# Prompt attention on one core: the sum of the probabilities taken by the value product, and the division put behind it

## What was changed

Each head's values get 32 columns of ones beside their 64 (`VW` = 96), so the value product gives 96 output rows: 64 of unnormalised output, and 32 that all hold the sum of the probabilities of each query. The exponential no longer sums its rows, and VectorE no longer scales the probabilities: the transposes wait for the exponential itself. ScalarE copies the 96 x 128 result to one of two buffers (`kept`), and VectorE, two query tiles later, inverts the 32 rows of sums twice into 64 partitions (`sums_inv`) and multiplies. The values are kept in two tiles a head, copied by two instructions of GpSimd instead of one, and the ones are set once at the start of the stage.

```diff
--- before.py
+++ after.py
@@ -883,16 +883,20 @@
     pt = [low.take(f"probsT{i}", [P, 4, P], F32) for i in range(2)]
     mask, ident_half = low.take("causal_mask", [P, P], BF16), low.take("ident_bf16", [P, P], BF16)
     qh, kh = low.take("q_head", [P, NT, QK], F32), ar.take("k_head", [P, NT, QK], F32)
-    mx, nb, rs, ri = (low.take(n, [P, NT], F32) for n in ("row_max", "neg_max", "row_sum", "row_inv"))
+    mx, nb = (low.take(n, [P, NT], F32) for n in ("row_max", "neg_max"))
     probs = [ar.take(f"probs{i}", [P, TQ], F32) for i in range(2)]
-    vh = [a.take(f"v_head{i}", [P, NT, VH], F32) for i, a in enumerate((ar, lora))]
+    VW, V_LOW = VH + VH // 2, 6
+    v_low = [a.take(f"v_head_low{i}", [P, V_LOW, VW], F32) for i, a in enumerate((ar, lora))]
+    v_high = [lora.take(f"v_head_high{i}", [P, NT - V_LOW, VW], F32) for i in range(2)]
+    kept = [lora.take(f"summed_values{i}", [P, P], F32) for i in range(2)]
+    sums_inv = lora.take("sums_inv", [VH, P], F32)
     q_hi, q_lo, k_hi, k_lo = ([lora.take(f"{n}{i}", [P, TQ], F32R) for i in range(2)] for n in ("q_hi", "q_lo", "k_hi", "k_lo"))
 
 
     LEAD = 4
     s = {n: sem(n) for n in (
         "ready gain_done q_head_ready k_head_ready v_head_ready unit_transposed unit_hi_done unit_lo_done scored "
-        "maxed biased exped inverted normed p_transposed p_copied pv_done out_copied").split()}
+        "maxed biased exped inverted normed p_transposed p_copied pv_done out_copied ones_set").split()}
 
 
     UNITS = [[(True, 0, 4, 0)], [(True, 4, 4, 0)], [(False, 0, 4, 0)], [(False, 4, 4, 0)], [(True, 8, 1, 0), (False, 8, 1, 1)]]
@@ -936,6 +940,11 @@
             nc.gpsimd.affine_select(out=mask[:, :], in_=mask[:, :], compare_op=ALU.is_ge, fill=MASKED, base=0,
                                     pattern=[[-1, P]], channel_multiplier=1).then_inc(s["ready"], 1)
             nc.gpsimd.tensor_copy(ident_half[:, :], ident[:, :]).then_inc(s["ready"], 1)
+
+            for i in range(2):
+                nc.gpsimd.memset(v_low[i][:, :, VH:VW], 1.0).then_inc(s["ones_set"], 1)
+                nc.gpsimd.memset(v_high[i][:, :, VH:VW], 1.0).then_inc(s["ones_set"], 1)
+            pool.wait_ge(s["ones_set"], 4)
 
             def prepare(n, par):
                 scale = lambda r, c: r[:, :, ds(n, 1)].broadcast_to([P, NT, c])
@@ -946,7 +955,8 @@
                 nc.gpsimd.tensor_mul(kh[:, :, NOPE:QK], g.kpe_tok[:, :, :], scale(g.rk, ROPE)).then_inc(s["k_head_ready"], 1)
                 if not isinstance(n, int) or n > 1:
                     pool.wait_ge(s["pv_done"], LEAD + n * NCH - NCH)
-                nc.gpsimd.tensor_copy(vh[par][:, :, :], g.v_tok[:, :, ds(n * VH, VH)]).then_inc(s["v_head_ready"], 1)
+                nc.gpsimd.tensor_copy(v_low[par][:, :, 0:VH], g.v_tok[:, 0:V_LOW, ds(n * VH, VH)]).then_inc(s["v_head_ready"], 1)
+                nc.gpsimd.tensor_copy(v_high[par][:, :, 0:VH], g.v_tok[:, V_LOW:NT, ds(n * VH, VH)]).then_inc(s["v_head_ready"], 1)
 
             def head(n, par, first, last):
                 if first:
@@ -979,13 +989,12 @@
                 act.wait_ge(s["biased"], n * NT + (t + 1))
                 act.wait_ge(s["p_transposed"], LEAD + n * NCH + before(t - 1))
                 act.activation(probs[(par + t) % 2][:, 0:m].rearrange("p (a b) -> p a b", a=pieces), scores(t), ACT.Exp,
-                               bias=nb[:, t:t + 1], scale=SCALE, accum_out=rs[:, t:t + 1]).then_inc(s["exped"], 1)
+                               bias=nb[:, t:t + 1], scale=SCALE).then_inc(s["exped"], 1)
 
             def keep_output(n, par, t):
                 act.wait_ge(s["pv_done"], LEAD + n * NCH + before(t + 1))
-                w = min(P, TP - t * P)
-                act.copy(g.attnT[VH * par:VH * par + VH, ds(n // 2, 1), t * P:t * P + w]
-                                      .rearrange("p o t -> p (o t)"), banks[0:VH, 7, 0:w]).then_inc(s["out_copied"], 1)
+                act.wait_ge(s["normed"], LEAD + n * NT + t - 1)
+                act.copy(kept[(par + t) % 2][0:VW, :], banks[0:VW, 7, 0:P]).then_inc(s["out_copied"], 1)
 
             def head(n, par, first, last):
                 if first:
@@ -1018,6 +1027,7 @@
         @block.vector
         def _(v):
             v.sem_inc(s["unit_lo_done"], LEAD)
+            v.sem_inc(s["normed"], LEAD)
             nc.vector.tensor_mul(g.gg[:, :], g.gcol[:, G_QN:G_QN + 1], g.gcol[:, G_KN:G_KN + 1]).then_inc(s["gain_done"], 1)
             v.wait_ge(s["gain_done"], 1)
 
@@ -1045,6 +1055,17 @@
                 v.wait_ge(s["maxed"], n * NT + (t + 1))
                 nc.vector.tensor_scalar(nb[:, t:t + 1], mx[:, t:t + 1], -SCALE, None, ALU.mult).then_inc(s["biased"], 1)
 
+            def normalise(n, par, t):
+                w = min(P, TP - t * P)
+                o = kept[(par + t) % 2]
+                v.wait_ge(s["out_copied"], LEAD + n * NT + (t + 1))
+                v.wait_ge(s["normed"], LEAD + n * NT + t)
+                for a in (0, VH // 2):
+                    nc.vector.reciprocal(sums_inv[a:a + VH // 2, 0:w], o[VH:VW, 0:w]).then_inc(s["inverted"], 1)
+                v.wait_ge(s["inverted"], (n * NT + t) * 2 + 2)
+                nc.vector.tensor_mul(g.attnT[VH * par:VH * par + VH, ds(n // 2, 1), t * P:t * P + w]
+                                     .rearrange("p o t -> p (o t)"), o[0:VH, 0:w], sums_inv[:, 0:w]).then_inc(s["normed"], 1)
+
             def head(n, par, first, last):
                 if first:
                     for u in range(NU):
@@ -1052,17 +1073,19 @@
                     maxima(0, 0, 0)
                     maxima(0, 0, 1)
                 for t in range(NT):
-                    v.wait_ge(s["exped"], LEAD + n * NT + (t + 1))
-                    nc.vector.reciprocal(ri[:, t:t + 1], rs[:, t:t + 1]).then_inc(s["inverted"], 1)
-                    v.wait_ge(s["inverted"], n * NT + (t + 1))
-                    pr = probs[(par + t) % 2][:, 0:(t + 1) * P]
-                    nc.vector.tensor_scalar(pr, pr, ri[:, t:t + 1], None, ALU.mult).then_inc(s["normed"], 1)
+                    if t >= 2:
+                        normalise(n, par, t - 2)
+                    elif not first:
+                        normalise(n - 1, 1 - par, NT - 2 + t)
                     if t + 2 < NT:
                         maxima(n, par, t + 2)
                     elif not last:
                         maxima(n + 1, 1 - par, t + 2 - NT)
                     if not last and 1 <= t <= NU:
                         split_lo(n + 1, 1 - par, t - 1)
+                if last:
+                    normalise(n, par, NT - 2)
+                    normalise(n, par, NT - 1)
 
             heads(v, head)
 
@@ -1101,18 +1124,20 @@
                 if j == 0:
                     pe.wait_ge(s["out_copied"], LEAD + n * NT + t)
                 for x in range(m):
-                    mm = pe.matmul(banks[0:VH, 7, 0:P], vh[par][:, j + x, :], pt[(par + c) % 2][:, x, :],
+                    v = v_low[par][:, j + x, :] if j + x < V_LOW else v_high[par][:, j + x - V_LOW, :]
+                    mm = pe.matmul(banks[0:VW, 7, 0:P], v, pt[(par + c) % 2][:, x, :],
                                    start=j + x == 0, stop=j + x == t)
                 mm.then_inc(s["pv_done"], 1)
 
             def head(n, par, first, last):
                 if first:
                     pe.wait_ge(s["ready"], 3)
+                    pe.wait_ge(s["ones_set"], 4)
                     for u in range(NU):
                         transpose_unit(0, u, u)
                     score(0, 0, 0)
                     score(0, 0, 1)
-                pe.wait_ge(s["v_head_ready"], n + 1)
+                pe.wait_ge(s["v_head_ready"], n * 2 + 2)
                 c, behind = 0, None
                 for t in range(NT):
                     if t + 2 < NT:
@@ -1121,7 +1146,7 @@
                         score(n + 1, 1 - par, t + 2 - NT)
                     if not last and 1 <= t <= NU:
                         transpose_unit(n + 1, t - 1)
-                    pe.wait_ge(s["normed"], n * NT + (t + 1))
+                    pe.wait_ge(s["exped"], LEAD + n * NT + (t + 1))
                     for j, m in chunks(t):
                         pe.wait_ge(s["p_copied"], LEAD + n * NCH + c)
                         for x in range(m):
```

## What the kernel has to compute

```python
def _prompt_attention(q, k, v):
    ...
    def block(args):
        qblk, i = args
        qpos = i * Q_BLOCK + jnp.arange(Q_BLOCK)
        s = jnp.einsum('bqhd,bkhd->bhqk', qblk, k).astype(jnp.float32) * ATTN_SCALE
        s = jnp.where(kpos[None, :] <= qpos[:, None], s, -jnp.inf)
        p = jax.nn.softmax(s, axis=-1).astype(v.dtype)
        return jnp.einsum('bhqk,bkhd->bqhd', p, v)
```

## Where the time went without the edit

| | before |
|---|---|
| median of 3 runs | 2230.85 us (2229.38 to 2235.08) |
| span of the profiled execution | 2234.7 us |
| TensorE matmul busy, whole span | 2081.9 us (93%) |
| VectorE busy, whole span | 939.4 us (42%) |
| ScalarE busy, whole span | 796.7 us (36%) |
| first and last instruction of prompt attention | 381.68 us and 644.77 us |

### Its profile

The page is one execution under the profiler, slowest core; times in us unless marked ns, Lnnn a source line. Parts: engine busy times, 40 slices in busy tenths (PEclk is TensorE's granted clock), DMA queues, the critical chain, the costliest instruction groups (busy, mean ns, idle before and its releaser), DMA issues. The chain is left out here.

```text
span 2234.7 us, 37940 instructions
## 1 busy us (share of the span) xinstructions
PE 2081.9 (93%) x13252; PEld 1903.0 (85%) x13252; DVE 939.4 (42%) x1647; ACT 796.7 (36%) x1690; POOL 435.9 (20%) x392
## 2 busy tenths in 40 slices
PE   6999647999978999999999969799999999999998
PEld 5999536777757888888888849599999999999998
DVE  5111464665535666666666671341222122122222
ACT  5100223565645555555555631231211112122121
POOL 3222344101000000000000042232222222222211
PEclk8999869999988999999999969799999999999999
DMA  4211010000012222222222011102021120211202
GB/s 122 48 47 38 22 44 1 1 1 0 0 54 62 65 64 62 63 63 63 62 63 63 17 38 38 47 6 71 20 57 47 33 70 15 60 46 29 75 11 94
DMA packets 180303, 99.49 MB, mean 45 GB/s; under 512 B 52100, under 2 KB 177122, under 8 KB 180244
## 3 DMA queue, kind: packets, MB, share of 16 engines
q1 hardware_dynamic: 180070, 98.41, 16.0%
q10 hardware_dynamic: 174, 0.30, 0.1%
HBM read 93.07 MB, written 5.60 MB: 44 GB/s over the span
## 5 line engine op out<-in xcount | busy, mean ns | idle before, releaser
L1629 PE MATMUL banks<-comb_hi,pageT_hi 128*128 128x272 f32 x1024 | 233.6, 309 | 0.0
L1524 DVE TENSOR_REDUCE k_sums<-k_sq 128x8 f32<-128x512 f32 x256 | 174.1, 680 | 91.5 <-ACT k_sq L1357 91.5
L1629 PE MATMUL banks<-comb_hi,pageT_lo 128*128 128x272 f32 x1024 | 212.5, 290 | 0.0
L1629 PE MATMUL banks<-comb_lo,pageT_hi 128*128 128x272 f32 x1024 | 211.4, 288 | 0.0
L1357 ACT ACTIVATE k_sq<-banks 128x512 f32<-128x512 f32 x256 | 151.9, 593 | 141.2 <-PE banks L1629 138.6
L1921 DVE TENSOR_TENSOR xT<-xT,banks 128x1074 f32<-128x1074 f32 x64 | 81.5, 1274 | 277.5 <-PE banks L240 277.5
L1911 DVE TENSOR_TENSOR relu_squared<-relu 128x1074 f32<-128x1074 f32 x32 | 40.9, 1278 | 307.2 <-ACT relu L1825 307.2
L240 PE MATMUL banks<-a_hi,w_down_hi 128*128 128x358 f32 x768 | 168.2, 327 | 0.0
L240 PE MATMUL banks<-a_hi,w_down_lo 128*128 128x358 f32 x768 | 167.7, 326 | 0.0
L240 PE MATMUL banks<-a_lo,w_down_hi 128*128 128x358 f32 x768 | 167.6, 326 | 0.0
L1825 ACT ACTIVATE relu<-banks 128x1074 f32<-128x1074 f32 x32 | 34.2, 1068 | 362.4 <-PE banks L240 354.1
(11 more groups left out here) (359 smaller groups left out, 4120.0 us busy)
## 6 DMA issues: line engine op xcount, KB each, us to landing
page_latents<-in_cache_kv_latent SPq DMA_DIRECT2D x256, 128.0 KB, 2.0
w_up_raw<-in_w_up SPq DMA_DIRECT2D x32, 512.0 KB, 4.3
w_down_raw<-in_w_down SPq DMA_DIRECT2D x64, 256.0 KB, 2.9
w_in_raw<-in_w_in SPq DMA_DIRECT2D x17, 512.0 KB, 3.8
page_ropes<-in_cache_k_rope SPq DMA_DIRECT2D x256, 16.0 KB, 1.7
w_o_raw<-in_w_o SPq DMA_DIRECT2D x8, 512.0 KB, 3.9
out_y_prompt<-y_tile SPq DMA_DIRECT2D x8, 512.0 KB, 3.1
x_tile<-in_x_prompt SPq DMA_DIRECT2D x7, 512.0 KB, 10.3
```

Of the source, the lines that this page charges most:

```text
L1524: nc.vector.tensor_reduce(ksum[par][:, j, :], sq[j % 2][:, :].rearrange("p (h c) -> p h c", h=H), AX_X, ALU.add)\
L1629: mm = pe.matmul(banks[:, 2 * (j % 2) + half, 0:WC], x[j % AHEAD][:, k, :], w[par][:, k, half, :], start=k == 0 and a == 0, stop=k == KL - ...
```

## A guess before measuring

The prediction took TensorE to bound prompt attention, and VectorE's added work to delay it: 18 us for seven heads, plus 1.5 us for the ends, less 2, about +17 us. Predicted 2248 us, range 2235 to 2264.

## On the chip

The edit cost 0.64% of the run time.

The changed kernel takes 2247.98 us (median of 4 runs, 2246.7 to 2250.52), the kernel before 2232.12 us beside it. The ratio is 1.0064, with a 95% interval of 1.0046 to 1.0082: slower by about 16 us, or 10 to 18 us by the interval.

The account below looks back on a forecast made before the run.

Parts of the forecast that it names:

- No cost from 96 weight columns in place of 64: In the value product on TensorE: the same 128 columns are streamed, so the wider weights were expected to cost nothing.
- The price of a reciprocal: On VectorE, in the new normalisation: 6.3 ns an element, so an estimated 0.94 us for 128 elements a partition.
- VectorE's work of about 30 us a head: With two reciprocals and a multiply a query tile, VectorE's work fills about 30 of the head's 31 us, unevenly spread.
- Where it would hurt: Step 2 of a head: VectorE's 3.9 us against TensorE's 2.8 delay the split; the next transposes start over 1 us late.
- VectorE's lag: In prompt attention's heads: VectorE's late work costs 2.6 us a head, 18 us for seven; long last steps let it catch up.
- the ends: Setting the ones at the start of the stage and the last normalisation at its end: 1.5 us together.
- The give-back of 2 us: Scaling of probabilities and ScalarE's row sums removed: hardly waited for, so only 2 us come back over the stage.
- The strongest way to the other side: Not slower: long steps' slack absorbs VectorE's lag, ScalarE's shorter exponential brings 5 us: 2226 us; chances same 0.11, faster 0.05.

## Review

### Why the prediction had the time right, and where it was wrong

The prediction gave 2248 us, and the changed kernel took 2247.98 us. Two of its terms were each wrong by about 20 us, in opposite directions, and the errors cancelled: that the number came out is luck.

**Main cause.** The change does two things. It puts two reciprocals of 32 x 128 behind each query tile, 942 ns each; replaced by copies, the changed kernel took 2213.6 us beside 2236.2 for the kernel before, so over the copies they cost about 38 us (34 us by the length of prompt attention in the profiled executions). They cost so much because VectorE's work for a head, 30.6 busy us, then exceeds the 28.9 us that TensorE needs. And it widens the value product from 64 to 96 columns, which frees TensorE's weight loads of gaps of 0.17 us at the switches between that product and the wider ones around it; that alone, in the kernel before, was worth 24 us (2212.1 against 2236.2 us; 22.4 us in prompt attention). Together they leave about 16 us lost, of which 11.3 show in prompt attention (264.1 us before, 275.4 after).

**"No cost from 96 weight columns in place of 64": the step that failed.** It cost nothing, but it gained 24 us. The gaps stood in the trace of before (13.1 us of idle time in 180 us before the weight loads of the value product, 7.7 before the scores' and 4.7 before the transposes', with no other engine to blame), and the prediction read TensorE's busy time instead: 58.5 us in 60, and from that a bound of 6 us (6.5, worked out over the 263 us of the stage) on all that the stage could save. A matmul's end is modelled and runs over a gap, so a busy TensorE still had some 2.6 us a head to give: a head took 31.5 us with 64 columns and 28.9 or 28.8 us with 96 or 65. The idle time of the weight loads shows such gaps, the busy time of the matmuls doesn't; it overstates them a little, as about 3.4 us a head of it went with 96 columns and 2.6 us came back as time. The Trainium skill, "TensorEngine Tiling (Array Packing)", Key Properties, says that changing the tiling mode drains TensorE, and it lists 128x64 as a mode of its own.
**The price of a reciprocal: right.** Estimated at 0.94 us from two other sizes, measured at 942 ns. So was VectorE's work of about 30 us a head: 54.8 busy us in 60, over a head of 33.5 us, are 30.6 us.

**Where it would hurt: right in kind.** The prediction had the next head's transposes start over 1 us late in an early step of a head, because VectorE's split of the ones before stands behind the normalisation; the trace has them wait 1.67 us for it in that step. But it took the loss for one of uneven steps, which a slack in the long steps would end. With the normalisation behind the maxima and the split, the same work in another order, the kernel took 2251.9 us, no less, though there the output copy waited for the multiply instead. VectorE's list as a whole is too long: in the changed kernel it is busy for 91% of the heads' time, and of the 15.5 us left in 180 only 1.7 are put down to another engine.

**VectorE's lag, the second term that was mis-sized.** The prediction gave 18 us for the heads and 1.5 us for the ends. The ends fit: the stage's first steps took 0.75 to 1.0 us more, with the memsets of the ones in front of the first head, and the last multiply ends 0.75 us after the last copy. The rest was counted from a head of 31.5 us, as if TensorE needed that long. From the 28.9 us that TensorE needs once the gaps are gone, VectorE's 33.5 us are 4.6 us a head, and over the whole kernel 40 us lie between the wide product alone (2212.1 us beside 2236.2) and the change (16 us above the kernel before), or 34 us in prompt attention. About 1 us a head of it is no reciprocal: VectorE's multiply met GpSimd's preparation of the next head and took 1.0 to 1.5 us in place of 0.28. With copies in place of both reciprocals it never did, and its longest took 0.29 us. The fallen clock is small: heads at a mean clock of 0.95 took 33.4 to 33.8 us, heads at 1.00 33.3 us.

**The give-back of 2 us** for the scaling and the row sums can't be seen as a term of its own. The changed kernel without reciprocals and the kernel before with the wide product alone differ by 1.5 us (2213.6 and 2212.1 us), which is within their spreads (0.3 us in prompt attention), so moving the scaling behind the product was worth about nothing by itself, with the two copies and the multiply counted in.

**The strongest way to the other side**, a slack that absorbs VectorE's lag, did not happen, and its 2226 us left out the gain from the width as well. One reciprocal and a copy in place of two reciprocals took 2221.9 us, 14 us faster than before. The second reciprocal costs about 30 us and the first 8 (24 and 10 in prompt attention). With one, VectorE's busy time a head is 24.4 us, below the 28.9 us that TensorE needs; the second brings it to 30.6 us, above them.

**The two effects don't add.** In the changed kernel with a product of 64 columns the time was 2255.2 us, by the ratios to the kernel before only about 5 us more than with 96 (8.6 us in prompt attention): where TensorE waits for VectorE anyway, a gap costs little. The same 96 columns are worth 24 us where TensorE is the bound.

### What to carry to other kernels

Before you call TensorE full, read the idle time of its weight loads by group: short gaps that no other engine ends, at each switch between products of different width, can be time. Here they stood around a product of 64 output rows, and one more output row removed them. Before you put an elementwise division behind a product, price it by its elements per partition and not by its rows, and add it to that engine's list for a whole period. When a change brings two effects, time each alone: a sum that fits the total doesn't show that its terms do. When kernels differ by a few microseconds in one stage, compare the length of that stage as well.

### What the runs showed of the hardware

- VectorE's reciprocal goes by the elements of a partition: 155 ns for 1, 543 ns for 64, 942 ns for 128, 2387 ns for 358, about 6.3 ns an element on top of about 0.14 us, whether 32, 96 or 128 partitions take part. A copy of 32 x 128 took 284 ns out of the output buffer (`kept`) and 244 ns out of `sums_inv`.
- VectorE's multiply of 64 x 128, with both inputs in SBUF, took 1.30, 1.52, 1.26 and 1.00 us where it met GpSimd's preparation of a head, in four heads in a row, and 0.28 us nearly everywhere else:

```profile
479.31 1.65 POOL L952 TENSOR_TENSOR q_head<-q_tokens,q_scale 128x864 f32 x1 [17.05 <-PE banks L1105]
479.58 1.52 DVE L1066 TENSOR_TENSOR attnT<-summed_values,sums_inv 64x128 f32 x1
```

  It ends 0.14 us after the GpSimd instruction, in each of the four. The Trainium skill, "SBUF — State Buffer", Who interferes with whom, has a tensor_tensor with both inputs in SBUF contend with GpSimd's reads; the trace agrees. It is about 1 us in such a head. With one reciprocal a tile the two met only twice and briefly (0.68 and 0.56 us), with none not at all; no run took it away with both reciprocals in place.
- TensorE's granted clock fell to 1.2 GHz in the heads of the changed kernel, after pauses. In four stretches of one head:

```profile
500.00:504.00 4.00, 2.33 (x19) 1.92 (x18) 3.66 (x7) 1.76 (x5) 0.00 (x0) 1.00 0.00 0
504.00:507.00 3.00, 3.00 (x13) 2.60 (x11) 2.79 (x5) 1.56 (x4) 0.00 (x0) 0.50 0.00 0
507.00:510.00 3.00, 2.73 (x21) 2.30 (x20) 2.76 (x5) 1.93 (x5) 0.00 (x0) 0.94 0.00 0
510.00:513.00 3.00, 3.00 (x21) 2.51 (x22) 2.90 (x5) 1.19 (x2) 0.01 (x1) 1.00 0.00 0
```

  TensorE was busy for 2.33 of 4 us, then ran for about 3 us at half speed. VectorE sets the pace there, and most of it is hidden: three heads at a mean clock of 0.95 took 33.4, 33.8 and 33.7 us, the two behind them, at 1.00, 33.3 us each.
